# Both first halves of a head pair on the lower 64 partitions, and rope's rotation in two operations

### What is the reference?

```python
def apply_rope(x, cos, sin):
    ...
    x1, x2 = jnp.split(xf, 2, axis=-1)
    rot = jnp.concatenate([-x2, x1], axis=-1)
    return (xf * c + rot * s).astype(x.dtype)
...
def layer_ab(h, w_in, w_out, lam_p, subln, pool_w, pool_scale, lambda_init, cos, sin):
    B, L, _ = h.shape
    proj = h @ w_in
    q, k, v, u, gate = jnp.split(
        proj, [DIFF_QK, 2 * DIFF_QK, 2 * DIFF_QK + DIFF_WIDTH,
               2 * DIFF_QK + DIFF_WIDTH + POOL_WIDTH], axis=-1)
    q = apply_rope(q.reshape(B, L, DIFF_HEADS, 2, DIFF_HEAD_DIM), cos, sin)
    k = apply_rope(k.reshape(B, L, DIFF_HEADS, 2, DIFF_HEAD_DIM), cos, sin)
    v = v.reshape(B, L, DIFF_HEADS, DIFF_V_DIM)
    ...
    a = diff_attention(q, k, v, lam)
    a = (rmsnorm(a, subln) * (1.0 - lambda_init)).reshape(B, L, DIFF_WIDTH)
    b = multiscale_pool(u, pool_w, pool_scale)
    y = jnp.concatenate([a, b], axis=-1) * jax.nn.silu(gate)
    return y @ w_out
```

### What does the change do?

The columns of the query and key weights are put in another order on the host, so that of the 128 channels of a head the first halves of both components come out on partitions 0 to 63 and the second halves on 64 to 127. The rotation is then two products of 64 partitions. The tables follow; the second layer gets a sine table of its own. A key store writes 128 consecutive rows; a query store puts the components together again, in two DMAs in place of one for each of the high and the low part. Keys are put together at the load, in two DMAs in place of one. The waits count accordingly.

```diff
@@ def load_keys
-    sp.dma_start(c.k_stack[g % 2][:, :, cols].bitcast(F32), d["k"][g].rearrange("m r p t -> (r p) m t")[:, :, cols]
-                 ).then_inc(c.k_loaded[g % 2][half], 16)
+    by_component = d["k"][g].rearrange("r (h m p) t -> m (r h) p t", h=2, m=2)
+    for m in range(2):
+        sp.dma_start(c.k_stack[g % 2][:, m, cols].bitcast(F32), by_component[m][:, :, cols]).then_inc(c.k_loaded[g % 2][half], 16)
@@ def target
-                return tuple(d["k"][steps[i][2], :, part, :, at:at + OWN] for part in range(2))
+                return tuple(d["k"][steps[i][2], part, :, at:at + OWN] for part in range(2))
@@ SyncE of the projection
+            def store_query(i):
+
+                g, r = steps[i][1], ropes_before[i]
+                hi_to, lo_to = (d[n][g].rearrange("(m h p) t -> h m p t", m=2, h=2) for n in ("q_hi", "q_lo"))
+                sp.wait_ge(rest_ready, r + 1)
+                for h in range(2):
+                    sp.dma_start(hi_to[h], rounded[r % 2][h * HD:(h + 1) * HD, 0:QN].bitcast(F32)).then_inc(rounded_stored[r % 2], 16)
+                for h in range(2):
+                    sp.dma_start(lo_to[h], stage[i % STAGES][h * HD:(h + 1) * HD, 0:QN].bitcast(F32)).then_inc(stored[i % STAGES], 16)
+
             def store(i):
+                if queries(i):
+                    store_query(i)
+                    return
@@ VectorE of the projection
-                    for src, dst in ((0, 32), (32, 0), (64, 96), (96, 64)):
-                        rot = dve.scalar_tensor_tensor(rotated[r % 2][dst:dst + 32, 0:n], bank[src:src + 32, 0:n], factor,
-                                                       sin[ring][src:src + 32, col:col + n], ALU.mult, ALU.mult)
+                    for src, dst in ((0, HD), (HD, 0)):
+                        rot = dve.scalar_tensor_tensor(rotated[r % 2][dst:dst + HD, 0:n], bank[src:src + HD, 0:n], factor,
+                                                       sin[ring][src:src + HD, col:col + n], ALU.mult, ALU.mult)
                     rot.then_inc(rotations, 1)
@@ scores of the attention
-                    pe.wait_ge(k_loaded[r][n // 2], 16 * (h // 2 + 1))
+                    pe.wait_ge(k_loaded[r][n // 2], 32 * (h // 2 + 1))
@@ host
-              "k": (HEADS, 2, 2, HD, SEQ), "v": (SEQ // P, P, BANK)}
+              "k": (HEADS, 2, P, SEQ), "v": (SEQ // P, P, BANK)}
-    return np.concatenate([cos, cos, cos, cos]), np.concatenate([sin, -sin, sin, -sin])
+    return np.concatenate([cos, cos, cos, cos]), np.concatenate([sin, sin, -sin, -sin]), np.concatenate([sin, -sin, sin, -sin])
+def halves_first(w):
+
+    return w.reshape(DM, -1, 2, 2, HD // 2).transpose(0, 1, 3, 2, 4).reshape(DM, -1)
+    w0 = np.concatenate([halves_first(w0[:, :2 * qk]), w0[:, 2 * qk:]], axis=1)
```

More of the change, by code:

```diff
@@ L276, in stored_before, with queries, rounds_stored_before @@
         def stored_before(i):
-            return 16 * sum(stores(j) for j in range(i % STAGES, i, STAGES))
+            return sum(stores(j) * (32 if queries(j) else 16) for j in range(i % STAGES, i, STAGES))
+        def queries(i):
+            return steps[i][0] == "own" and steps[i][1] < N_Q
+        rope_steps = [i for i in range(len(steps)) if ropes(i)]
+        def rounds_stored_before(r):
+            return sum(32 if queries(rope_steps[j]) else 16 for j in range(r % 2, r, 2))
         def target(i):
@@ L369, in _ @@
                 if gates == -1:
-                    for r in range(2):
-                        sp.wait_ge(rounded_stored[r], 16 * len(range(r, ropes_before[-1], 2)))
+                    for r in range(ropes_before[-1], ropes_before[-1] + 2):
+                        sp.wait_ge(rounded_stored[r % 2], rounds_stored_before(r))
                     for i_next in range(i - 1, i - 1 + STAGES):
@@ L438, in round_off @@
                 if r >= 2:
-                    act.wait_ge(rounded_stored[r % 2], 16 * (r // 2))
+                    act.wait_ge(rounded_stored[r % 2], rounds_stored_before(r))
                 act.activation(rounded[r % 2][:, 0:n], stage[i % STAGES][:, 0:n].bitcast(F32), ACT.Copy).then_inc(rounded_ready, 1)
@@ L1133, in _ @@
             sp.dma_start(c.cos1, a["rope_cos"][:, 0:QN]).then_inc(c.tables1_loaded, 16)
-            sp.dma_start(c.sin1, a["rope_sin"][:, 0:QN]).then_inc(c.tables1_loaded, 16)
+            sp.dma_start(c.sin1, a["rope_sin1"]).then_inc(c.tables1_loaded, 16)
             for n in range(NEXT):
@@ L1919, in rope_tables, with core_inputs @@
     cos, sin = np.cos(ang), np.sin(ang)
-    return np.concatenate([cos, cos, cos, cos]), np.concatenate([sin, -sin, sin, -sin])
-def core_inputs(core, x, cos, sin):
+    return np.concatenate([cos, cos, cos, cos]), np.concatenate([sin, sin, -sin, -sin]), np.concatenate([sin, -sin, sin, -sin])
+def core_inputs(core, x, cos, sin, sin1):
     first = core * OWN
@@ L1944, in core_inputs @@
     return {"x": np.concatenate([window, x[tokens]]), "rope_cos": np.ascontiguousarray(cos[:, positions]),
-            "rope_sin": np.ascontiguousarray(sin[:, positions]), "hidden": hidden, "pool_edge": edge,
+            "rope_sin": np.ascontiguousarray(sin[:, positions]), "rope_sin1": np.ascontiguousarray(sin1[:, positions[:QN]]), "hidden": hidden, "pool_edge": edge,
             "hide_first": np.full((1, HD), -HIDE if core == 0 else 0.0, np.float32)}
+def halves_first(w):
+    return w.reshape(DM, -1, 2, 2, HD // 2).transpose(0, 1, 3, 2, 4).reshape(DM, -1)
 def pieces(w, columns):
@@ L1973 @@
     x = np.asarray(inputs["x"])[0]
-    cos, sin = rope_tables()
-    maps = [{f"in_{name}": array for name, array in {**shared, **core_inputs(core, x, cos, sin)}.items()}
+    cos, sin, sin1 = rope_tables()
+    maps = [{f"in_{name}": array for name, array in {**shared, **core_inputs(core, x, cos, sin, sin1)}.items()}
             for core in range(CORES)]
```

### What did one profiled run look like?

One profiled execution on the slowest core, in us unless ns is written; L12 is line 12 of the kernel. 1 busy time (PEld: TensorE's weight loads), 2 busy tenths in 40 slices (PEclk: granted clock), 3 DMA queues, 4 the chain that ended last, 5 costly groups with the idle time before them and its releaser, 6 DMA issues. The chain is left out here.

```text
span 624.3 us, 8494 instructions; the slowest of 8 cores (607.6 to 624.3 us)
## 1 busy us (share of the span) xinstructions
PE 535.3 (86%) x3088; PEld 467.0 (75%) x3088; DVE 357.4 (57%) x700; ACT 274.7 (44%) x653; POOL 163.9 (26%) x204
## 2 busy tenths in 40 slices
PE   1898999899898989965775989999798879799895
PEld 1788898888898889855773767777576569699674
DVE  2656853627456473411214876777543669967773
ACT  4553231322233131131223885868642654466652
POOL 1036303122030321310001553443410105652101
PEclk9999999898999999978786999999798888999798
DMA  8788241414153321326998301420194116663041
GB/s 216 225 267 289 90 129 67 147 50 149 48 150 80 120 89 47 99 78 186 216 236 282 136 2 44 160 68 15 44 312 158 34 67 177 177 207 102 35 134 68
DMA packets 48267, 81.21 MB, mean 130 GB/s; under 512 B 6482, under 2 KB 33234, under 8 KB 48226
## 3 DMA queue, kind: packets, MB, share of 16 engines
q1 hardware_dynamic: 48226, 80.67, 42.0%
HBM read 61.98 MB, written 16.25 MB: 125 GB/s over the span
## 5 line engine op out<-in xcount | busy, mean ns | idle before, releaser
L665 PE MATMUL bank<-in_hn_hi,stock 128*128 128x256 f32 x512 | 98.7, 291 | 0.0
L665 PEld LDWEIGHTS bank<-in_hn_hi,stock 128*128 128x128 f32 x512 | 84.0, 199 | 0.3
L440 ACT ACTIVATE in_rounded<-in_stage 128x256 fp32r<-128x256 f32 (+1 forms) x36 | 15.2, 423 | 147.3 <-DMA k<-in_rounded 80.2
L665 PE MATMUL bank<-stock,in_hn_hi 128*128 128x512 f32 x256 | 79.7, 392 | 0.0
L665 PE MATMUL bank<-in_hn_lo,stock 128*128 128x256 f32 x256 | 74.2, 290 | 0.0
L895 DVE TENSOR_REDUCE da_neg_max<-bank 128x1 f32<-128x512 f32 (+1 forms) x96 | 51.1, 573 | 38.5 <-PE bank L996 18.0
L665 PE MATMUL bank<-in_hn_hi,in_w_hi 128*128 128x320 f32 (+1 forms) x128 | 45.7, 357 | 20.1 <-DVE in_w_lo L403 17.5
L609 DVE SCALAR_TENSOR_TENSOR in_rotated<-bank,in_sin 32x256 f32<-32x256 f32 (+1 forms) x144 | 61.6, 428 | 1.9
L498 POOL TENSOR_TENSOR in_stage<-in_direct,in_rotated 128x256 f32<-128x256 f32 (+1 forms) x36 | 28.0, 778 | 109.3 <-DVE in_rotated L609 64.6
L665 PEld LDWEIGHTS bank<-stock,in_hn_hi 128*128 128x128 f32 x256 | 47.5, 188 | 9.6
L403 DVE TENSOR_TENSOR in_w_lo<-in_w_raw,in_w_hi 128x1024 fp32r<-128x1024 f32 x16 | 20.4, 1272 | 56.1 <-ACT in_w_hi L414 56.0
(11 more groups left out here) (225 smaller groups left out, 1285.0 us busy)
## 6 DMA issues: line engine op xcount, KB each, us to landing
in_w_raw<-in_w_in SPq DMA_DIRECT2D x24, 512.0 KB, 6.1
raw<-in_w_in SPq DMA_DIRECT2D x18, 512.0 KB, 4.7
in_x<-in_x SPq DMA_DIRECT2D x16, 512.0 KB, 9.2
stock<-k SPq DMA_DIRECT2D x8, 1024.0 KB, 9.4
k<-in_rounded SPq DMA_DIRECT2D x32, 128.0 KB
k<-in_stage SPq DMA_DIRECT2D x32, 128.0 KB
v<-in_stage SPq DMA_DIRECT2D x16, 256.0 KB
raw<-in_ab_w_out SPq DMA_DIRECT2D x8, 512.0 KB, 5.7
```

Of the source, the lines that this page charges most:

```text
L440: act.activation(rounded[r % 2][:, 0:n], stage[i % STAGES][:, 0:n].bitcast(F32), ACT.Copy).then_inc(rounded_ready, 1)
L665: mm = pe.matmul(bank, still, moving, start=(k == 0 and n_pass == 0), stop=(k == KT - 1 and n_pass == 2))
```

### How long did it take before?

| what | value |
| --- | --- |
| time, median of 3 runs | 622.55 us (621.79 to 623.05) |
| profiled execution, slowest core | span 624.3 us; the 8 cores 607.6 to 624.3 us |
| busy, whole span | PE 535.3 us (86%), DVE 357.4 (57%), ACT 274.7 (44%), POOL 163.9 (26%) |
| 60 to 260 us (the key and value blocks), PE busy in five stretches of 40 us | 37.08, 38.07, 36.19, 37.98, 38.24 us |
| the same, DVE busy | 27.00, 17.71, 26.64, 18.55, 20.93 us |
| the same, share of the DMA engines | 0.37, 0.26, 0.41, 0.28, 0.21 |
| granted TensorE clock in them | 1.00, 0.96, 0.91, 1.00, 1.00 |
| PE waits, 262 to 340 us | 15.7 us for DVE `in_w_lo`, 7.2 us for the load of `da_pool_w` |

### Faster or slower?

The edit cost 1.8% of the run time.

The changed kernel takes 634.63 us (633.9 to 635.49) against 622.8 us for the kernel before; the ratio is 1.0175, with a 95% interval of 1.0137 to 1.0213. It is 11 to 12 us slower (the medians are 11.8 us apart, the ratio gives 10.9). The forecast was 619.6 us, faster.

A forecast was written before the change was run, and what follows sets the result against it. The prediction took TensorE as nearly full from 60 to 260 us, with SyncE's queue setting the pace inside a block. Its sum was 622.6 - 3.5 (earlier block heads) + 0.5 (new DMAs) = 619.6 us, range 614 to 624.5.

The forecast's parts named there:

- TensorE is nearly full from 60 to 260 us: Between 60 and 260 us TensorE is busy for 187.6 of 200 us, so at most some 12 us can be won.
- The rotation loses 31 us of work on VectorE: In 36 query and key steps two of four rotation products go, 0.86 us a step, 31 us of VectorE work.
- 3.5 us of it would arrive: Head start of seven blocks and the last split weight: at most 7 us from the shorter rotation, half taken, 3.5 us.
- SyncE is the narrow part: In the chain behind the rotation, a key store pair takes SyncE about 4.3 us; inside a block its queue loses the saving.
- Eight more query stores and eight more key loads: New DMAs at some 0.5 us of issue each, mostly where TensorE has banks in hand; 0.5 us counted against the change.
- The strongest way to the other side: Longer SyncE queue ahead of the attention: gate stores, first scores 2 to 3 us later, 625 us; slower by over 0.2%: 0.20.

### Why was the prediction wrong?

**The main cause.** The change altered the shapes of three groups of DMAs, and with them how many of the 16 DMA engines carry each; the time follows that. (Gains and losses in us are differences of ratios, times 625 us. "Spread" is said of DMAs cut or laid out so that each begins with 32 or more rows.) Key loads went from one DMA of 128x2x1024 to two whose source is 4x32x1024 and ran at 85 to 105 GB/s with 0.24 of the DMA engines busy; spreading them again, as four DMAs of 32 partitions, took the changed kernel from 1.0175 of the kernel before to 0.9724, or 28 us. Query stores went from 128x320 to 2x32x320 and drained at 49 GB/s; spreading them, as DMAs of 32 rows, took the changed kernel to 1.0008, which is 0.0167 or 10 us. Key stores went the other way, from 2x64x256, which had drained at 48 GB/s with 0.13 of the engines busy, to 128x256. That alone, in the kernel before, brought it to 595.8 us, ratio 0.9535 (0.949 to 0.9581). With key loads and query stores both spread, the changed kernel took 597.5 us, ratio 0.9553: a gain of 0.0447, close to the 0.0465 of the key stores alone. From there the losses of 0.0171 (query stores) and 0.0451 (key loads) lead to 1.0175. That this sum closes is no test, as the losses are the steps between the same runs; the tests are that each loss is the same with and without the other (0.0451 and 0.0455, 0.0167 and 0.0171), and that the gain appears by itself in the kernel before.

The Trainium skill, "DMA: Bandwidth & Descriptors", section "Why a DMA increments its semaphore by 16 and not by 1", states that a DMA runs on the largest number of engines up to 16 that divides the slowest dimension, other than 1, of both of its access patterns. By that rule the key stores of before and the query stores of after run on 2 engines and the key loads of after on 4. The trace agrees: 2/16 = 0.125 against a share of 0.13, and 4/16 = 0.25 against 0.24. The share is a mean over all 16; no view here lists the engines one by one.

Where the time went, as starts of instructions in us, each the median of the 8 cores of a profiled run:

| kernel | last product of a key or value block | last gate product | first score | first transpose for the second layer, behind the output projection | span |
| --- | --- | --- | --- | --- | --- |
| before | 264.2 | 313.4 | 319.0 | 490.2 | 615.8 |
| changed | 262.6 | 309.7 | 319.1 | 503.6 | 630.0 |
| changed, key loads spread | 263.1 | 296.9 | 303.6 | 474.6 | 601.0 |
| changed, query stores spread | 252.2 | 298.9 | 307.8 | 491.7 | 617.7 |
| changed, both spread | 253.5 | 289.2 | 296.0 | 467.0 | 593.2 |
| before, key stores spread | 252.1 | 288.6 | 293.7 | 464.8 | 591.2 |

Spreading the key loads of the changed kernel moves nothing in the blocks (262.6 and 263.1). It takes 13.3 us out of the stretch up to the last gate product, 2.7 out of the one up to the first score and 13.5 out of the attention; behind it both take 126.4 us. The granted TensorE clock moves too. As a mean over its two levels, 2.4 and 1.2 GHz, it was 0.73 to 0.79 from 300 to 350 us on the 8 cores of the changed kernel, 0.83 to 0.90 with its key loads spread and 0.80 to 0.90 in the kernel before; TensorE was busy there for 29.4, 39.4 and 38.3 of the 50 us on core 5. How much of the 28 us is waiting and how much the lower clock was not separated.

Point by point:

- *TensorE is nearly full from 60 to 260 us, so about 12 us can be won in the blocks.* This held: with the key stores spread alone the blocks end 12.1 us earlier, and from 60 to 260 us TensorE is busy for 195.5 us in place of 187.6. What the step left out is the stretch behind it. From the last block to the last gate product the kernel before takes 49.2 us and the one with spread key stores 36.5. In the kernel before the last key store was issued by 276.6 us, and the first key load, which waits until the stores have landed, at 285.34, 8.7 us later (4.2 us with the key stores spread); loads of the weights that are still to be split stand in the queue behind.
- *The rotation loses 31 us of work on VectorE, 0.86 us a step.* The size was about right: 64x256 takes 426 ns (median) where 32x256 took 424, and VectorE's busy time fell by 26.8 us in all. That 3.5 us of it would arrive is not borne out. In the changed kernel with key loads and query stores spread, a rotation put back into four operations gave VectorE 30.8 us of work back and cost 1.3 us (598.8 against 597.5 us), within the scatter of the two. The shorter rotation was not run alone in the kernel before, where the stores land slowly, so its share there is not shown.
- *SyncE is the narrow part, 4.3 us for a pair of key stores, and its queue sets the pace inside a block.* This step failed, and with it the gain was missed. The chain was the right one (stores, release of the rounded buffers, ScalarE), but what was narrow in it was the landing of the stores and not SyncE. The last two pairs of a block started 5.4 us apart, SyncE issued for 4.0 us of them, and 256 KB at 48 GB/s need 5.5 us. ScalarE waited 73.2 us in all for these stores; with the key stores spread it waited 18.2 us. The step also took 4.3 us as a fixed price of two DMAs, though the diff shows that the store's shape changes: the first pair of the same block took 1.05 us, and after the change a pair took 0.75 us. The term for this, a gain of 28 us, is not in the sum at all.
- *Eight more query stores and eight more key loads cost 0.5 us of issue each, 0.5 us in all on the path.* This term failed too, and it put the forecast on the wrong side: it measured 10 us for the stores and 28 us for the loads. Issue time was counted, and not the time that the engines need to drain. Query stores of 320 KB a step at 49 GB/s take some 6.7 us (an estimate). ScalarE waited 26.3 us in all for rounded buffers with queries in them, against 9.3 in the kernel before and 15.0 with the query stores spread, and TensorE 11.2 us for x tiles, against 4.6 with them spread; the blocks end 10.4 us earlier then. The key loads delayed the split weights, the first score and the pooling weights (a wait of 11.2 us on a core where the kernel before had 5.3), and made the stretch from the first score to the first transpose for the second layer 184.5 us, against 171.2 before; spread, they gave 171.0.
- *The strongest way to the other side: a queue crowded by more DMAs makes it 625 us.* The side was right, the mechanism wrong, and 634.6 us lies 10 us beyond it. With the number of query stores doubled once more the changed kernel became faster, 624.95 us, and with the number of key loads doubled too it took 597.5 us.

The gain of 28 us and the losses of 39 us (0.0622 of 625) do not come from the rotation. Both hung on how an access pattern begins.

### What carries over to other kernels?

When a layout changes, write down the shape of each DMA on both sides, before and after, and look at its outermost dimension: 2 or 4 there makes a narrow pipe, even if the bytes and the rows are the same. Cutting a transfer by that dimension, so that each piece begins with 32 or more rows, was worth more here than the extra issues cost; smaller pieces were not run. A flat, low rate in the DMA line of the profile (48 GB/s at a tenth of the engines) is the mark to look for, also in a kernel that is already tuned. Issues of 2 to 4 us between others of 0.4 us are a weaker one: with the key stores spread in the kernel before, the issue of three gate stores still took SyncE 8.18 us and that of one load of pooling weights 6.11 us.

### What was not expected of the hardware?

DMAs on few engines can slow the ones behind them that use all. The x tiles, whose shape did not change, landed in 9.2 us (median) with the narrow key stores in the queue and in 4.6 us after the change; the sine tables took 8.1 and 4.2 us. With the key stores spread in the kernel before they took 5.5 and 5.3 us. The cosine tables hardly moved: 4.6 us before, 3.9 after, 5.0 with the key stores spread alone. From the DMA issues of before and then of after (KB each, median us to landing):

```profile
in_x<-in_x SPq DMA_DIRECT2D x16, 512.0 KB, 9.2
...
in_sin<-in_rope_sin SPq DMA_DIRECT2D x7, 128.0 KB, 8.1
```

```profile
in_x<-in_x SPq DMA_DIRECT2D x16, 512.0 KB, 4.6
...
in_sin<-in_rope_sin SPq DMA_DIRECT2D x7, 128.0 KB, 4.2
```

Once a few narrow DMAs were under way here, the issue of the next one took up to 3.5 us of SyncE (0.5 us for the first of a block), and all that stands behind it in program order was late as well. Which of the two ways of delay costs more, the queue of issues or the engines themselves, was not taken apart.
